# Low parts of 11 weight pairs: from GpSimd to VectorE, in program order

## The chip, the cores and the metric

One Trainium2 chip, a program on all 8 of its cores, each core with its own rows of the sequence and no traffic between cores. The time is in device microseconds (us) of the slowest core. A measurement is the median of several runs.

## The reference

A hybrid decoder block in float32 (SEQ 2048, D_MODEL 1024, one layer) and a final RMSNorm:

```python
h = rms_norm(x, norm_g[layer])
proj = h @ w_in[layer]
u_ssm, z_ssm, q, k, v, z_attn, q_mem, z_mem, gate_logits = jnp.split(proj, split_at, axis=-1)
y = s5_ssm(u_ssm, ...)
y = jax.nn.gelu(y)
y = y * jax.nn.sigmoid(y @ w_glu[layer] + b_glu[layer])
o_ssm = y * jax.nn.silu(z_ssm)
...
o_attn = o_attn * jax.nn.silu(z_attn)
...
o_mem = o_mem * jax.nn.silu(z_mem)
...
merged = (gates[:, :, 0] * (o_ssm @ w_br_ssm[layer])
          + gates[:, :, 1] * (o_attn @ w_br_attn[layer])
          + gates[:, :, 2] * (o_mem @ w_br_mem[layer]))
x = x + merged @ w_out[layer]
```

`s5_ssm` is a complex diagonal state-space scan over the sequence. `o_attn` comes from three groups of heads with causal sliding windows at dilations 1, 4 and 16, `o_mem` from an attention into 256 memory rows.

## The kernel before, in words

**Products in three passes.** Every float32 product is made on TensorE from two parts of each operand: a high part (rounded to the matmul's own float32 form) and a low part, what the rounding left. Each product is three matmuls, high by high, high by low, low by high (`three_pass`, lines 1652 to 1654). So every weight tile has to be split before it is used: ScalarE rounds it (`high`, line 749, `rgh<-w_raw`), and then the low part is the difference (`rgl<-w_raw,rgh`).

**Weight pairs and beats.** Weights come in pairs of 128-column tiles, 1 MB, loaded by SP into two raw buffers `w_raw`. Five pairs stay in SBUF for the first phase, in which all eight chunks of the sequence are projected. The second phase is a list of 48 beats (`BEATS`), one pair each: 0 to 2 the queries, 3 to 6 the keys and values, 7 and 8 the queries of the memory attention, 9 to 12 its keys and values, 13 to 22 and on the silu paths, gates and the rest. The pair of a beat is split into one of two buffers `rgh`/`rgl` while earlier beats run. A beat has 2 to 6 units of 24 matmuls. A 2-unit beat is some 6 us of matmuls at full clock, and other work of TensorE stands between beats.

**The order on each engine is written out by hand**, as one loop over the beats per engine. In beat b:

- SP first loads the pair of beat b+3 (`load_pair`, line 461). Its wait, `wait_split`, is for the low part of the pair that used the same raw buffer, that of beat b+1, which is made in beat b-1. Behind it in SP's queue stand the reversed bias rows (`load_mirrored`, line 578, beats 0 to 4; it waits for an earlier bias turn on TensorE) and the inputs of the next state-space chunk (`load_v`, lines 595, 597 and 600, the last one `v_w`).
- TensorE makes the units of the beat. Then follow, where the beat has them, the chunk inputs (`chunk_inputs`, line 1862, twelve chunks in beats 2 to 10, numbers 5, 6 and 7 in beat 6, then one a beat), the bias turn (lines 1840, 1844, 1849), the attention over the last probabilities, the turn of probabilities (`turn_probabilities`, lines 1948, 1950, 1951, in beats 7, 9, 11, 13) and the next scores (lines 1913, 1919, in beats 6, 8, 10, 12).
- ScalarE evicts the units, makes the high part of the pair of beat b+2 (it has to wait for the last unit of beat b, which used the same buffer), evicts the chunk inputs (lines 923, 925), splits normalised rows (line 785), and in beats 6, 8, 10 and 12 makes the exponentials (line 954).
- VectorE scales the normalised rows (line 1167), weighs the chunk inputs (`weigh_chunks`, lines 1413 and 1418: eight products and four sums per chunk), makes the low part of the pair of beat b+2 unless GpSimd does (`low`, line 1150), makes the low part of normalised rows (line 1172), the bias table (lines 1386 to 1398), and in beats 6, 8, 10 and 12 the biased scores and their minimum (`negate_and_min`, lines 1489 and 1491).
- GpSimd makes the low parts that `POOL_AT` names (line 725): in beats 2 to 12, so those of the pairs of beats 4 to 14. It has nothing else to do there but one memset.

The place in VectorE's loop:

```python
                for v in chunks_at(b):
                    weigh_chunks(v)
                low(b + N_STAY + 2)
                for what, j in JOB_BEATS.get(b, []):
                    if what not in ("recip", "scale"):
                        job_step(what, j)
                if 1 <= b <= len(ATT):
                    bias_table(b - 1)
                if b in A_AT and A_AT.index(b) < 4:
                    negate_and_min(A_AT.index(b))
```

`on_pool(i)` tells if a pair's low part is GpSimd's; `wait_split` waits for the count of finished low parts of the engine that makes it (`w_lo` or `w_lo_pool`).

Of the kernel before, what the change touches and what calls it, by code (L numbers as in the profile page):

```python
# [118 lines left out]
GELU_AT = 25  # L119
SPLIT_AT = (32, 33, 34)  # L120

POOL_AT = tuple(range(2, 13))


def build_program(nc, x_all, w_all, w_glu, gains, b_gate, b_glu, ssm_lam, ssm_b, ssm_c, ssm_d, rel_bias, buckets,
# [238 lines left out]
    def on_pool(i):  # L364

        return i - N_STAY - 2 in POOL_AT

# [1892 lines left out]
```

## Time and profile before

| what | us |
|---|---|
| median of 3 runs | 765.36 |
| lowest and highest of them | 760.8 and 766.48 |
| the profiled execution, its slowest core (core 5), first to last instruction | 777.6 |
| the same execution, core 3 | 763.5 |
| the same execution, fastest core (core 2) | 748.4 |

A run's time also has what lies around the span of the instructions. The profiled execution is another one than the three runs, and its cores differ in the granted clock of TensorE, so rows of it are compared within one core. On core 5 TensorE is busy for 742.5 of 777.6 us, VectorE 485.7, ScalarE 346.2, GpSimd 54.2.

How to read rows: a timeline row is the start, the duration, the engine (SPq is SP's queue of DMA issues), the line of the kernel, the operation, what is written from what, the shapes and the count of merged instructions. In square brackets stands the idle time of the engine in front of it and what ended it. PE is TensorE, DVE VectorE, ACT ScalarE, POOL GpSimd.

### The profile page before, as it was taken

The page shows a single profiled execution, that of the slowest core. Times are in us where ns is not written, and L with a number is a line of the kernel's source. Part 1 is how long each engine was busy: PE and PEld are TensorE (multiplying, and loading weights), DVE is VectorE, ACT ScalarE, POOL GpSimd, SP SyncE. Part 2 cuts the span into 40 slices and gives each one's busy share as a digit, 9 for nine tenths or more (in the row PEclk, how much of TensorE's full clock was granted, in tenths as well). Part 3 has the DMA queues.
Part 4 walks back from the last instruction along what each step waited for, and adds up shares of the span by engine and source line. Part 5 has one row for each costly group of instructions (what it writes and reads, how often), then busy time and mean ns, then how long its engine had stood idle before and what let it go on. Part 6 is the DMA issues. An engine that isn't in the chain of part 4 may idle for free.

```text
span 777.6 us, 13287 instructions; the slowest of 8 cores (748.4 to 777.6 us)
## 1 busy us (share of the span) xinstructions
PE 742.5 (95%) x5524; PEld 714.5 (92%) x5524; DVE 485.7 (62%) x792; ACT 346.2 (45%) x581; POOL 54.2 (7%) x18
## 2 busy tenths in 40 slices
PE   7899999999999987969999999999999999989995
PEld 7799999999999987959989989999999999889995
DVE  4989978978897574545667623532321335977764
ACT  6750662643636342313365444431323467453353
POOL 0000000000000002231124450000000000000000
PEclk9999999999999988877888879976666788899998
DMA  8661454756467597464536446848831634378751
GB/s 252 210 220 55 135 143 97 203 137 150 86 180 200 174 257 177 124 154 148 156 113 197 140 123 198 211 140 227 240 113 28 197 91 174 113 257 294 251 183 55
DMA packets 110056, 128.41 MB, mean 165 GB/s; under 512 B 30823, under 2 KB 97163, under 8 KB 101676
## 3 DMA queue, kind: packets, MB, share of 16 engines
q1 hardware_dynamic: 109996, 127.56, 56.4%
q8 instruction: 44, 0.72, 0.4%
q14 instruction: 16, 0.13, 0.1%
HBM read 99.44 MB, written 28.10 MB: 164 GB/s over the span
## 4 chain that ended last, share of the span: by engine, by line
PE 77%; DMA 7%; DVE 5%; ACT 4%; SPq 3%; issue 3%; DVEq 0%; ACTq 0%
PE bank L1652 19%; PE bank L1653 19%; PE bank L1654 19%; PE bank L1862 4%; DMA v_w<-rot_d 3%; DMA w_raw<-w_all 2%; PE bank L1897 2%; PE bank L1896 2%; ACT rgh L749 2%; DVE rgl L1150 1%; PE bank L1926 1%; SPq L595 1%; DMA mirrored<-bias_d 1%; PE bank L1984 1%; DMA gate_d<-gst 1%
## 5 line engine op out<-in xcount | busy, mean ns | idle before, releaser
L1150 DVE TENSOR_TENSOR rgl<-w_raw,rgh 128x2048 fp32r<-128x2048 f32 (+1 forms) x37 | 83.2, 2248 | 115.6 <-ACT rgh L749 115.3
L1652 PE MATMUL bank<-h1h,w1h 128*128 128x256 f32 x512 | 148.1, 289 | 4.3 <-DVE w1l L1142 3.2
L1653 PE MATMUL bank<-h1l,w1h 128*128 128x256 f32 x512 | 145.5, 284 | 0.0
L1654 PE MATMUL bank<-h1h,w1l 128*128 128x256 f32 x512 | 145.4, 284 | 0.0
L1652 PE MATMUL bank<-hoh,rgh 128*128 128x256 f32 x432 | 136.9, 317 | 2.9 <-DVE rgl L1150 2.2
L1653 PE MATMUL bank<-hol,rgh 128*128 128x256 f32 x432 | 130.1, 301 | 0.0
L1654 PE MATMUL bank<-hoh,rgl 128*128 128x256 f32 x432 | 129.8, 301 | 0.0
L749 ACT ACTIVATE rgh<-w_raw 128x2048 fp32r<-128x2048 f32 (+1 forms) x48 | 90.2, 1880 | 33.9 <-PE bank L1654 26.3
L1652 PEld LDWEIGHTS bank<-h1h,w1h 128*128 128x128 f32 x512 | 98.7, 193 | 6.7 <-issue 6.5
L1652 PEld LDWEIGHTS bank<-hoh,rgh 128*128 128x128 f32 x432 | 93.1, 216 | 7.3 <-issue 3.6
L1653 PEld LDWEIGHTS bank<-h1l,w1h 128*128 128x128 f32 x512 | 98.9, 193 | 0.0
L1654 PEld LDWEIGHTS bank<-h1h,w1l 128*128 128x128 f32 x512 | 98.8, 193 | 0.0
L1653 PEld LDWEIGHTS bank<-hol,rgh 128*128 128x128 f32 x432 | 92.9, 215 | 2.7 <-issue 2.3
L1654 PEld LDWEIGHTS bank<-hoh,rgl 128*128 128x128 f32 x432 | 92.6, 214 | 0.0
L725 POOL TENSOR_TENSOR rgl<-w_raw,rgh 128x2048 fp32r<-128x2048 f32 x11 | 51.7, 4697 | 407.6 <-ACT rgh L749 407.6
L1413 DVE TENSOR_TENSOR v_t<-bank,v_w 128x224 f32<-128x224 f32 x96 | 32.7, 382 | 36.6 <-ACT uown L925 36.6
L1158 DVE TENSOR_REDUCE x_sqs<-sq 128x256 f32<-128x2048 f32 x12 | 45.8, 3818 | 15.0 <-ACT sq L758 15.0
L1862 PE MATMUL bank<-v_u,v_m 128*128 128x256 f32 x96 | 31.0, 481 | 10.8 <-DMA v_w<-rot_d 10.8
L1652 PE MATMUL bank<-oh,rgh 128*128 128x256 f32 x128 | 36.3, 284 | 2.1 <-issue 2.1
L1652 PE MATMUL bank<-w1h,h1h 128*128 128x256 f32 x128 | 36.6, 286 | 0.0
L1654 PE MATMUL bank<-oh,rgl 128*128 128x256 f32 x128 | 36.2, 283 | 0.0
L1653 PE MATMUL bank<-ol,rgh 128*128 128x256 f32 x128 | 36.2, 283 | 0.0
(323 smaller groups left out, 1628.1 us busy)
## 6 DMA issues: line engine op xcount, KB each, us to landing
w_raw<-w_all SPq DMA_DIRECT2D x50, 1024.0 KB, 6.9
xb<-x_all SPq DMA_DIRECT2D x12, 1024.0 KB, 6.4
u_d<-ev SPq DMA_DIRECT2D x16, 384.0 KB, 4.8
v_u<-u_d SPq DMA_DIRECT2D x48, 128.0 KB
ca_d<-ca SPq DMA_DIRECT2D x8, 384.0 KB, 3.2
rot_d<-rot SPq DMA_DIRECT2D x8, 384.0 KB, 3.0
m_d<-m SPq DMA_DIRECT2D x8, 384.0 KB, 4.0
toep_d<-kpad SPq DMA_DIRECT2D x64, 48.0 KB, 2.6
```

Source lines behind the costliest of these rows:

```text
L595: sp.dma_start(v_u[:, i, e, :], src).then_inc(done, 16)
L725: nc.gpsimd.tensor_tensor(lo, w_raw[:, i % 2, :, 0:kt, :], hi.bitcast(F32), ALU.subtract).then_inc(w_lo_pool, 1)
L749: nc.scalar.activation(pair_parts(i)[0][:, :, 0:kt, :], w_raw[:, i % 2, :, 0:kt, :], ACT.Copy).then_inc(w_hi, 1)
L1150: nc.vector.tensor_tensor(lo, w_raw[:, i % 2, :, 0:kt, :], hi.bitcast(F32), ALU.subtract).then_inc(w_lo, 1)
L1158: nc.vector.tensor_reduce(x_sqs[:, :], sq[:, :, :].rearrange("p k c -> p c k"), AX.X, ALU.add).then_inc(x_red, 1)
L1413: ins = nc.vector.tensor_tensor(v_t[:, e, 2 * g:2 * g + 2, :, :], val[:, 2 * g:2 * g + 2, :, :], w[:, g, :, :].unsqueeze(2).to_broadcast(( ...
L1652: nc.tensor.matmul(out, ah, bh, start=(start and n == 0), stop=False)
L1653: nc.tensor.matmul(out, ah, bl, start=False, stop=False)
L1654: mm = nc.tensor.matmul(out, al, bh, start=False, stop=(stop and n == len(pairs) - 1))
L1862: mm = nc.tensor.matmul(psum[3 + a][:, NC * e:NC * (e + 1)], v_m3[:, i, g, :], v_u[:, i, g, :], start=True, stop=True)
L1896: nc.tensor.matmul(out, ca3[:, g, :], xs[:, TG * o + g, :], start=True, stop=False)
L1897: mm = nc.tensor.matmul(out, toep3[:, g, :], uown[:, TG * o + g, :], start=False, stop=True)
```

## The change

`POOL_AT` becomes empty. `on_pool` is then false for every pair, so GpSimd makes no low part, `low` on VectorE makes all 48 in the place shown above, and every `wait_split` counts the same counter.

```diff
-POOL_AT = tuple(range(2, 13))
+POOL_AT = ()
```

## Rows read from the trace of the kernel before

**Rows 1.** Cores: span and mean granted TensorE clock.
```profile
core 3: 763.5 us, clock 0.940
core 5: 777.6 us, clock 0.885
```

**Rows 2.** Core 5: costliest groups (busy, mean ns); line 1150 (count: min/median/max ns).
```profile
L725 POOL TENSOR_TENSOR rgl<-w_raw,rgh 128x2048 fp32r<-128x2048 f32 x11 | 51.7, 4697 | 407.6 <-ACT rgh L749 407.6
...
L1150 DVE TENSOR_TENSOR rgl<-w_raw,rgh x37: 1758/2292/2294, 259.9 to 760.3; 128x2048 fp32r<-128x2048 f32 x34, 128x1536 fp32r<-128x1536 f32 x3
```

**Rows 3.** Windows, cores 3, 3, 5: PE, PEld, DVE, ACT, POOL busy, clock, DMA.
```profile
373.00:458.00 85.00, 80.87 (x639) 74.71 (x640) 53.38 (x123) 43.87 (x110) 35.59 (x8) 1.00 0.48 149
...
301.00:307.00 6.00, 5.25 (x16) 4.54 (x17) 2.66 (x7) 0.75 (x4) 3.85 (x1) 0.50 0.88 281
...
299.00:302.00 3.00, 2.80 (x7) 2.27 (x8) 0.28 (x1) 0.37 (x2) 3.00 (x1) 0.50 0.96 249
```

**Rows 4.** Core 3, timeline of VectorE: scale and split, beats 3 and 7.
```profile
322.23 6.91 DVE L1167 SCALAR_TENSOR_TENSOR xb<-xb,g_in,rinv 128x256 f32<-128x256 f32 x8 [11.42 <-ACT rinv L773]
...
334.05 6.38 DVE L1172 TENSOR_TENSOR hpl<-xb,hph 128x2048 fp32r<-128x2048 f32 x1
...
407.51 3.25 DVE L1167 SCALAR_TENSOR_TENSOR xb<-xb,g_in,rinv 128x256 f32<-128x256 f32 x8
...
416.36 2.28 DVE L1172 TENSOR_TENSOR hml<-xb,hmh 128x2048 fp32r<-128x2048 f32 x1
```

**Rows 5.** Core 3, timeline of GpSimd, beat 3.
```profile
321.48 4.59 POOL L725 TENSOR_TENSOR rgl<-w_raw,rgh 128x2048 fp32r<-128x2048 f32 x1 [16.63 <-ACT rgh L749]
```

**Rows 6.** Core 5, timeline of VectorE: the split of beat 3.
```profile
331.70 2.28 DVE L1172 TENSOR_TENSOR hpl<-xb,hph 128x2048 fp32r<-128x2048 f32 x1
```

**Rows 7.** Timeline of TensorE, core 3; the last row is core 5's.
```profile
301.75 3.78 PE L1862 MATMUL bank<-v_u,v_m 128*128 128x256 f32 x8 [3.69 <-DMA v_w<-rot_d]
...
341.23 0.99 PE L1844 MATMUL bank<-mirrored,perm 128*128 128x192 f32 x2 [4.62 <-DVE bias L1395]
...
355.08 0.79 PE L1862 MATMUL bank<-v_u,v_m 128*128 128x256 f32 x1 [5.53 <-DMA v_w<-rot_d]
...
387.51 0.70 PE L1862 MATMUL bank<-v_u,v_m 128*128 128x256 f32 x2 [0.96 <-DMA v_w<-rot_d]
...
408.39 0.82 PE L1948 MATMUL bank<-ident,tsc 128*128 128x128 f32 x6
...
420.14 0.38 PE L1652 MATMUL bank<-hmh,rgh 128*128 128x256 f32 x1
...
428.95 1.04 PE L1948 MATMUL bank<-ident,tsc 128*128 128x128 f32 x8
...
446.52 0.33 PE L1950 MATMUL bank<-ident,tsc 128*128 128x128 f32 x1 [0.34 <-ACT tsc L954]
...
299.20 3.17 PE L1862 MATMUL bank<-v_u,v_m 128*128 128x256 f32 x7 [3.90 <-DMA v_w<-rot_d]
```

**Rows 8.** Core 3, timeline of SP's queue, beat 6.
```profile
377.20 0.34 SPq L461 DMA_DIRECT2D w_raw<-w_all  x1
```

**Rows 9.** Core 3, timeline of VectorE: weighing and minimum, beats 6 to 10.
```profile
399.20 0.69 DVE L1413 TENSOR_TENSOR v_t<-bank,v_w 128x224 f32<-128x224 f32 x2 [5.02 <-ACT uown L925]
...
404.87 0.68 DVE L1489 SCALAR_TENSOR_TENSOR tsc<-bank,bias 128x512 f32<-128x512 f32 x1
...
423.56 0.68 DVE L1489 SCALAR_TENSOR_TENSOR tsc<-bank,bias 128x512 f32<-128x512 f32 x1
...
430.05 0.69 DVE L1413 TENSOR_TENSOR v_t<-bank,v_w 128x224 f32<-128x224 f32 x2 [3.76 <-ACT uown L925]
...
443.26 0.55 DVE L1489 SCALAR_TENSOR_TENSOR tsc<-bank,bias 128x384 f32<-128x384 f32 x1
```

**Rows 10.** Core 3, timeline of ScalarE: an exponential, a high part.
```profile
408.13 0.49 ACT L954 ACTIVATE tsc<-tsc,stat 128x256 f32<-128x256 f32 x1
...
427.84 1.91 ACT L749 ACTIVATE rgh<-w_raw 128x2048 fp32r<-128x2048 f32 x1
```

## The prediction, made before the changed kernel ran

> **What bounds the kernel now.** I first set the cores beside each other [rows 1]. Core 5, whose page is shown, ran at a mean granted clock of 0.885 and took 777.6 us; core 3 is the longest of those near 0.94, at 763.5 us, 1.9 us under the median of the runs (765.36). I work on core 3: the change's terms come from its rows and are added to 763.5, and the sum is then carried over to 765.36 as a difference. Next the costliest groups and the low part's own line [rows 2]: GpSimd makes 11 of the 48 low parts of this phase at 4.70 us each on core 5 (4.6 on core 3), and the same form on VectorE takes 2.29 us. Then the stretch in which they lie [rows 3]: from 373 to 458 us TensorE is busy for 80.9 of 85 us at full clock, VectorE 53.4, ScalarE 43.9, GpSimd 35.6. So TensorE is the bound, VectorE has 31 us free in sum, and the question is not throughput but order: what on VectorE now starts later, and whether TensorE waits for it. For that I followed the timelines of the queues from beat to beat.
>
> Program order decides. In beat b VectorE does: pending normalisation (scale), the weighing of chunk results, the low part of the pair of beat b+2, job splits, bias table, score minimum. Today the low part in beats 2 to 12 is skipped there; after the change everything behind it waits for it, and SP's next weight load (which waits for the low part) comes later or sooner with it. The counters of finished low parts are worked out from the same list, so the change does what it says.
>
> **Part 1, beats 3 and 4: what the change takes away.** GpSimd's low part in beat 3 runs 321.48 to 326.07 [rows 5]. VectorE's scale of eight instructions takes 6.91 us beside it and 3.25 us where GpSimd is idle; the split of beat 3 takes 6.38 us beside GpSimd's part of beat 4, that of beat 7 2.28 us alone [rows 4]. On core 5 the first of these kept its 2.28 us as well [rows 6], so the gain differs by core. On core 3 TensorE then idles 4.62 us for the bias table that stands behind the split [rows 7]. With nothing on GpSimd: scale 322.2 to 325.5, weighing 5.0 us (eight products and four sums, as from 399.20, with the bias table of 0.7 in front of 404.87 [rows 9]) to 330.5, the new low part to 332.8, split to 335.0, bias table (0.7) to 335.7. TensorE is ready for that at 336.6, so it starts at 336.6 for 341.2: 4.6 us gained. The next stall, 5.53 us at 355.08, is a load that SP issues only after this bias turn [rows 7], so it moves along whole and keeps the gain. The 1 MB weight load that waits for this low part is issued at 332.9 and no longer soon after 326.07, and may run into that chunk load: gain 0 to 4.6; I take 4.6.
>
> **Part 2, beat 6: one load behind the low part.** In beat 5 the weighing of chunk 4 ends at 377.8; GpSimd had made the low part beside it, and SP went on at 377.20 [rows 8]. VectorE's low part now runs 377.8 to 380.1, so SP goes on 2.9 us later with the weights and the inputs of chunk 6 behind them. TensorE already idles 0.96 us for their last load, until 387.51 [rows 7], so there is no slack: 2.9 us lost (0, if the load lands sooner beside other neighbours; 2.9 at most).
>
> **Part 3, beats 6 to 11: a chain through the score minimum.** Times are those of before, with parts 1 and 2 left out; the starts are in [rows 9], ScalarE's in [rows 10], TensorE's in [rows 7].
> Beat 6: weighing 399.2 to 404.2, low part to 406.5, bias table, so the minimum starts at 407.2 instead of 404.87. ScalarE's last exponential ends 3.75 us behind that start, at 410.95 (408.62). TensorE turned these probabilities from 408.39; now the second half waits and ends at 411.9 for 409.4: 2.5 us.
> Beat 7: scale 409.8 to 413.1, weighing to 418.7 (ScalarE, whose evictions and high part wait behind the exponentials, feeds it 2.3 us later), low part to 421.0, split of the memory rows to 423.2 for 418.6. TensorE's beat 9 needs that split; 2.4 us late by itself it would start at 422.5 (420.14), so it waits 0.7 us more: 3.2 in sum.
> Beat 8: weighing 423.2 to 428.2, low part to 430.5, minimum from 430.5 for 423.56, seven us late. The exponentials end at 434.3; the turn that began at 428.95 ends at 435.3 for 430.0: 5.3 in sum. SP's loads for chunk 10 wait for the low part of beat 7, five us later than now, so they land some five us later too; the late turn behind that chunk covers it.
> Beat 9: ScalarE's high part 434.8 for 427.84, weighing 436.9 (430.05) to 441.9, low part to 444.2.
> Beat 10: high part to 443.4, weighing 444.2 to 449.2, low part to 451.5, minimum from 451.5 for 443.26. Exponentials end at 454.6, and the turn of 446.52 comes 8.2 us late; beat 12 starts behind it.
> Beats 11 and 12: VectorE has no weighing left, so both low parts (4.2 us behind ScalarE's start of the high part, 6.5 with GpSimd) are there sooner than now: nothing. After that no wait is added, and later loads are issued by events that move along, so 8.2 us stay to the end. From below this is 2.5 us (only the first minimum counts), from above 11 low parts in a row, 25.2 us; I take the chain.
>
> **Part 4, the clock.** New unbroken gaps of TensorE: 3.9 us in beat 6, about 1.5 in beat 7, 3.0 in beat 9 (for chunk 10's loads) and 2.3 in beat 11. In the rows of before, a gap of 3.69 us is followed by six us at a granted 0.50 (1.2 of 2.4 GHz) on core 3, one of 3.90 us by three us at 0.50 and then full clock on core 5 [rows 3, 7], while gaps of about 1 us left the clock at 1.00 from 373 to 458. Three us at half clock are 1.5 us of work, six are 3.0. The gap in beat 6 is like those two: 1.5. That of beat 9 is nearer to them than to 1 us, and of its 1.5 the chain behind beat 10 takes up about 0.3: 1.2. The other two are nearer to 1 us: 0. So 2.7, of 0 to 9.
>
> **Sum on core 3:** -4.6 + 2.9 + 8.2 + 2.7 = +9.2 us, 763.5 to 772.7; carried to the median, 765.4 + 9.2 = 774.6, told as 775.
>
> **The rivals.**
> *The relief wins (not slower).* The low part on VectorE is 2.3 us shorter, and the hold of part 1 is gone. This decides if the late minimum of beat 6 is the only one that reaches TensorE, that is if VectorE's gaps in front of the weighings (5.02 and 3.76 us [rows 9]) swallow the later low parts. Then -4.6 + 2.5 = -2.1, 763 with the load of part 2 hidden; with the first minimum hidden too, and the half-clock stretch that follows the 4.62 us stall gone (3.0, as priced below), -7.6, some 757.8. Against it: the turn of 408.39 starts with the exponentials not yet ended, and VectorE's chain of two beats (weighing and low part twice, minimum, with ScalarE's 6 us between) is about 21 us where TensorE's two beats take 19. The Trainium skill speaks for this rival: Perfetto Trace Analysis, section Optimizing GPSIMD Operations, says to prefer other engines since GpSimd is generally slower; the duration rows agree, the program order is what stands against it. By that rule alone the time would fall to some 761 (the 4.6 us of part 1).
> *The load collision.* The displaced weight load of part 1 holds up the next chunk's load and the 4.6 us are given back there: +13.8, 779. For it: TensorE already waits for exactly that load. Against: the bias turn, and with it SP's chunk loads, come only from 336.6 on, when the weight load of 332.9 has had some us to itself.
> *The clock takes all.* All four gaps are followed by a stretch at 0.50, some by six us: parts 1 to 3 make 6.5, and 5 to 9 us for the clock make 777 to 781. For it: they stand behind one another in one stretch. Against: TensorE works for 19 us between them.
>
> **How the numbers follow.** Forecast 0.50 (its own range 769 to 778), relief wins 0.22, load collision 0.11, clock 0.17. A measurement of this kernel can tell about 1%, 7.7 us, from no change: under 757.7 is faster, over 773.0 slower. Of the relief 0.06 lies at or below 757.7, the other 0.16 within; of the forecast 0.17, where a term of part 2 or 4 falls away, lies within, 0.33 above; the other two lie above. So faster 0.06, same 0.33, slower 0.61. The range from 764 to 783 leaves out the lower end of the relief and the sum of all the worst bounds.
>
> **What would show it.** Right: the split in beat 3 at 2.28 us on every core, and no 4.6 us stall in front of the bias turn; 48 low parts on VectorE at 2.29 us; the minimum of beat 8 about seven us and that of beat 10 about eight us later against TensorE's beats; idle TensorE in front of the three turns of probabilities, ended by ScalarE's exponentials; a stall near 3.9 us in front of chunk 6. Wrong: the turns start as early as before (then part 3 is the step that failed), the stall in front of chunk 3 grows by what the bias turn gained (part 1), or the granted clock stays at 1.00 through beats 6 to 12 with the gaps there (part 4).

## The result, and the profile after

The changed kernel takes 773.12 us (median of 4 runs, 772.53 to 775.32); four runs of the kernel before (the three above and one more) have a median of 765.92, 7.2 us less. The ratio is 1.0119 with a 95% interval of 1.0081 to 1.0157, so the change costs some 9 us (6 to 12). The forecast was +9.2 us and 775.

The cores of the changed kernel, span and mean granted clock (the slowest, and the one worked on so far):

```profile
core 3: 768.1 us, clock 0.941
core 5: 770.8 us, clock 0.940
```

Against [rows 1] no core stands out by its clock now, and the slowest is close to the others. In the execution of before, cores 4 and 5 ran at a lower clock than the rest, as cores did in some runs of other kernels too, so means over cores below take its cores 0 to 3, 6 and 7 (and all eight of every other kernel), and ratios, unlike medians, leave such runs out, so that a ratio is not the quotient of two medians.

The low part's line on core 5 of the changed kernel:

```profile
L1150 DVE TENSOR_TENSOR rgl<-w_raw,rgh x48: 1751/2292/2293, 263.4 to 752.9; 128x2048 fp32r<-128x2048 f32 x45, 128x1536 fp32r<-128x1536 f32 x3
```

All 48 low parts are VectorE's, at the same 2.29 us [rows 2]. The change does what it says.

VectorE of the changed kernel, core 3 (timeline; the scale and the split of beat 3, the low part of beat 5, then the low part and the first score instruction of beats 6, 8 and 10):

```profile
317.68 3.26 DVE L1167 SCALAR_TENSOR_TENSOR xb<-xb,g_in,rinv 128x256 f32<-128x256 f32 x8 [9.14 <-ACT rinv L773]
...
328.06 2.28 DVE L1172 TENSOR_TENSOR hpl<-xb,hph 128x2048 fp32r<-128x2048 f32 x1
...
364.51 2.28 DVE L1150 TENSOR_TENSOR rgl<-w_raw,rgh 128x2048 fp32r<-128x2048 f32 x1
...
394.83 2.28 DVE L1150 TENSOR_TENSOR rgl<-w_raw,rgh 128x2048 fp32r<-128x2048 f32 x1
397.70 0.68 DVE L1489 SCALAR_TENSOR_TENSOR tsc<-bank,bias 128x512 f32<-128x512 f32 x1
...
418.59 2.28 DVE L1150 TENSOR_TENSOR rgl<-w_raw,rgh 128x2048 fp32r<-128x2048 f32 x1
420.79 0.69 DVE L1489 SCALAR_TENSOR_TENSOR tsc<-bank,bias 128x512 f32<-128x512 f32 x1
...
439.55 2.28 DVE L1150 TENSOR_TENSOR rgl<-w_raw,rgh 128x2048 fp32r<-128x2048 f32 x1
441.75 0.55 DVE L1489 SCALAR_TENSOR_TENSOR tsc<-bank,bias 128x384 f32<-128x384 f32 x1
```

Scale and split have their short durations, 3.26 for 6.91 and 2.28 for 6.38 [rows 4]. In beats 8 and 10 the low part ends just where the scores begin, in beat 6 the bias table stands between; before, the scores followed the weighing (and that table) [rows 9].

TensorE of the changed kernel, core 3 (timeline; inputs of chunks 1 to 3, the bias turn of beat 4, then each stall of beats 6 to 12):

```profile
314.58 1.89 PE L1862 MATMUL bank<-v_u,v_m 128*128 128x256 f32 x8
...
326.55 1.99 PE L1862 MATMUL bank<-v_u,v_m 128*128 128x256 f32 x8
...
331.15 1.57 PE L1844 MATMUL bank<-mirrored,perm 128*128 128x192 f32 x4 [2.60 <-DVE bias L1395]
...
341.92 2.59 PE L1862 MATMUL bank<-v_u,v_m 128*128 128x256 f32 x8 [1.96 <-DMA v_w<-rot_d]
...
376.53 3.05 PE L1862 MATMUL bank<-v_u,v_m 128*128 128x256 f32 x8 [3.24 <-DMA v_w<-rot_d]
...
400.28 0.66 PE L1948 MATMUL bank<-ident,tsc 128*128 128x128 f32 x4 [1.10 <-ACT tsc L954]
...
413.82 0.35 PE L1652 MATMUL bank<-hmh,rgh 128*128 128x256 f32 x1 [0.78 <-DVE hml L1172]
421.00 1.99 PE L1862 MATMUL bank<-v_u,v_m 128*128 128x256 f32 x8 [1.20 <-DMA v_w<-rot_d]
423.38 0.66 PE L1948 MATMUL bank<-ident,tsc 128*128 128x128 f32 x4 [0.39 <-ACT tsc L954]
...
432.97 1.99 PE L1862 MATMUL bank<-v_u,v_m 128*128 128x256 f32 x8 [1.86 <-DMA v_w<-rot_d]
...
443.97 0.33 PE L1950 MATMUL bank<-ident,tsc 128*128 128x128 f32 x1 [0.72 <-ACT tsc L954]
```

Two of the same rows in the kernel before, core 3, that the prediction did not have (inputs of chunks 1 and 2):

```profile
319.13 1.89 PE L1862 MATMUL bank<-v_u,v_m 128*128 128x256 f32 x8
...
333.69 2.92 PE L1862 MATMUL bank<-v_u,v_m 128*128 128x256 f32 x8 [2.67 <-DMA v_w<-rot_d]
```

Read each fence from its own 314.58 and 319.13, since the executions reach that point at different times. The bias turn comes 16.57 us behind it for 22.10 (341.23 in [rows 7]): 5.5 us sooner. From beat 6 on, more idle time than in [rows 7] stands ahead of chunk 6, the turns of probabilities and beat 9.

ScalarE's first exponentials of beats 6 and 8 in the changed kernel, core 3 (timeline):

```profile
399.13 0.51 ACT L954 ACTIVATE tsc<-tsc,stat 128x256 f32<-128x256 f32 x1 [7.51 <-DVE stat L1491]
...
422.23 0.51 ACT L954 ACTIVATE tsc<-tsc,stat 128x256 f32<-128x256 f32 x1 [9.84 <-DVE stat L1491]
```

The same two in the kernel before, core 3:

```profile
406.31 0.51 ACT L954 ACTIVATE tsc<-tsc,stat 128x256 f32<-128x256 f32 x1 [5.32 <-DVE stat L1491]
...
425.00 0.51 ACT L954 ACTIVATE tsc<-tsc,stat 128x256 f32<-128x256 f32 x1 [5.43 <-DVE stat L1491]
```

ScalarE has nothing to do for 7.5 and 9.8 us, 2.2 and 4.4 more than before, and waits for the minimum: the chain goes VectorE, ScalarE, TensorE.

Windows of the changed kernel, core 3 (columns as in [rows 3]):

```profile
343.00:346.00 3.00, 3.00 (x13) 2.71 (x12) 0.00 (x0) 0.71 (x1) 0.00 (x0) 0.53 0.95 269
...
373.00:458.00 85.00, 72.12 (x542) 63.78 (x541) 60.00 (x106) 39.07 (x96) 0.00 (x0) 0.98 0.48 141
...
377.00:380.00 3.00, 3.00 (x11) 2.48 (x10) 1.66 (x5) 0.75 (x4) 0.00 (x0) 0.55 0.77 204
...
420.00:426.00 6.00, 3.95 (x23) 3.16 (x24) 3.45 (x5) 3.54 (x11) 0.00 (x0) 1.00 0.61 172
...
433.00:436.00 3.00, 3.00 (x22) 2.51 (x23) 2.96 (x5) 1.07 (x5) 0.00 (x0) 1.00 0.15 33
```

From 373 to 458 us TensorE is busy for 72.1 of 85 us, where it was 80.9. VectorE has 60.0 of 85, so it is still no bound by its sum. Behind the gap at chunk 6 the clock is at 0.55.

**Marks.** So that many kernels can be compared, take the start of some TensorE instructions behind the start of chunk 1's inputs, as the mean over cores. The column of before is in us, the others are the difference from it (negative: earlier; E1 to E9 are the experiments, E2 and E8 by their first profiles).

| mark | before | after | E1 | E2 | E3 | E4 | E5 | E6 | E7 | E8 | E9 |
|---|---|---|---|---|---|---|---|---|---|---|---|
| chunk 2 | 13.77 | -1.7 | +0.3 | -1.6 | -1.6 | -1.6 | -1.4 | -0.5 | -1.9 | -2.0 | -2.0 |
| bias turn, beat 4 | 22.10 | -5.5 | 0.0 | -5.5 | -5.5 | -5.5 | -5.5 | -4.1 | -5.5 | -5.5 | -5.5 |
| chunk 3 | 34.43 | -6.0 | -0.1 | -5.8 | -5.3 | -4.3 | -4.5 | -3.6 | -5.1 | -9.0 | -9.1 |
| chunk 5 | 58.40 | -5.9 | -0.2 | -5.6 | -5.1 | -4.1 | -4.4 | -3.4 | -4.7 | -5.3 | -10.0 |
| chunk 6 | 66.82 | -2.8 | +2.5 | -5.8 | -6.0 | -5.0 | -1.5 | -0.5 | -1.6 | -6.2 | -11.0 |
| chunk 7 | 74.40 | -0.9 | +4.1 | -5.8 | -6.1 | -5.2 | -1.5 | +1.6 | +0.5 | -6.3 | -11.1 |
| turn, beat 7 | 87.70 | +0.4 | +5.4 | -5.8 | -4.9 | -5.1 | -0.3 | +2.8 | +1.8 | -6.3 | -11.1 |
| turn, beat 9 | 107.44 | +4.0 | +8.9 | -6.2 | -1.5 | -3.2 | +3.3 | +6.2 | +5.7 | -6.7 | -11.5 |
| turn, beat 11 | 124.48 | +7.3 | +12.3 | -6.5 | +2.1 | -2.1 | +6.7 | +9.8 | +8.7 | -7.1 | -11.8 |
| fold (first of line 1871) | 136.61 | +8.3 | +14.1 | -6.2 | +2.7 | -1.0 | +6.9 | +11.0 | +9.9 | -6.9 | -11.5 |

Read the column of after downwards: 5.5 to 6 us are gained by chunk 5, 3.1 are lost at chunk 6 and 1.9 behind it, and 9.2 between chunk 7 and the fold. Two executions of one kernel differ too: the second profile of E2 has -5.5 at the bias turn again, but -4.6 at chunk 5, -4.3 at chunk 7 and -3.9 at the fold, and that of E8 -7.7 at the fold. So a single mark behind chunk 3 is good to some 2 us, and steps between two marks are safer (chunk 7 to fold: -0.5 and +0.4 for E2).

### The profile page after: what moved, and what is told of

Read it like the earlier page. It is cut to its first block, busy times and chain, and to the rows that moved or that the text cites. A ratio compares the mean times of both kernels' runs of the same rounds, so it can differ in the third digit from the quotient of the medians.

```text
span 770.8 us, 13285 instructions; the slowest of 8 cores (762.0 to 770.8 us)
## 1 busy us (share of the span) xinstructions
PE 719.4 (93%) x5524; PEld 691.3 (90%) x5524; DVE 506.2 (66%) x803; ACT 345.1 (45%) x581; POOL 2.6 (0%) x7
## 4 chain that ended last, share of the span: by engine, by line
PE 68%; DVE 11%; DMA 8%; ACT 6%; issue 4%; SPq 3%; DVEq 0%; ACTq 0%
PE bank L1652 18%; PE bank L1653 17%; PE bank L1654 17%; DMA v_w<-rot_d 3%; DVE rgl L1150 2%; ACT rgh L749 2%; PE bank L1862 2%; PE bank L1897 2%; PE bank L1896 2%; DMA w_raw<-w_all 2%; DVE v_t L1413 1%; DMA g_in<-gains 1%; DVE t L1418 1%; PE bank L1926 1%; DMA mirrored<-bias_d 1%
## 5 line engine op out<-in xcount | busy, mean ns | idle before, releaser
L1150 DVE TENSOR_TENSOR rgl<-w_raw,rgh 128x2048 fp32r<-128x2048 f32 (+1 forms) x48 | 108.3, 2256 | 120.5 <-ACT rgh L749 120.2
L1652 PE MATMUL bank<-hoh,rgh 128*128 128x256 f32 x432 | 133.7, 309 | 4.2 <-DVE rgl L1150 3.5
L1653 PE MATMUL bank<-hol,rgh 128*128 128x256 f32 x432 | 127.1, 294 | 0.0
L1654 PE MATMUL bank<-hoh,rgl 128*128 128x256 f32 x432 | 126.7, 293 | 0.0
L1652 PEld LDWEIGHTS bank<-hoh,rgh 128*128 128x128 f32 x432 | 88.6, 205 | 8.1 <-DVE rgl L1150 4.3
L1653 PEld LDWEIGHTS bank<-hol,rgh 128*128 128x128 f32 x432 | 88.2, 204 | 2.8 <-issue 2.5
L1654 PEld LDWEIGHTS bank<-hoh,rgl 128*128 128x128 f32 x432 | 87.9, 203 | 0.0
L1158 DVE TENSOR_REDUCE x_sqs<-sq 128x256 f32<-128x2048 f32 x12 | 45.8, 3820 | 11.7 <-ACT sq L758 11.7
L1862 PE MATMUL bank<-v_u,v_m 128*128 128x256 f32 x96 | 28.6, 449 | 14.6 <-DMA v_w<-rot_d 14.6
L1862 PEld LDWEIGHTS bank<-v_u,v_m 128*128 128x128 f32 x96 | 20.4, 224 | 19.3 <-DMA v_w<-rot_d 15.8
```

Source lines behind the costliest of these rows:

```text
L1150: nc.vector.tensor_tensor(lo, w_raw[:, i % 2, :, 0:kt, :], hi.bitcast(F32), ALU.subtract).then_inc(w_lo, 1)
L1158: nc.vector.tensor_reduce(x_sqs[:, :], sq[:, :, :].rearrange("p k c -> p c k"), AX.X, ALU.add).then_inc(x_red, 1)
L1652: nc.tensor.matmul(out, ah, bh, start=(start and n == 0), stop=False)
L1653: nc.tensor.matmul(out, ah, bl, start=False, stop=False)
L1654: mm = nc.tensor.matmul(out, al, bh, start=False, stop=(stop and n == len(pairs) - 1))
L1862: mm = nc.tensor.matmul(psum[3 + a][:, NC * e:NC * (e + 1)], v_m3[:, i, g, :], v_u[:, i, g, :], start=True, stop=True)
```

## The experiments

Kernels that share a chip job are compared with the same runs of before. E1 to E4 shared one job, E5 to E8 a second; the last three runs shared a third.

**E1, give GpSimd the parts of beats 3 and 4 back.** The gain at the start should vanish and the loss behind it stay.

```diff
-POOL_AT = ()
+POOL_AT = (3, 4)
```

> GpSimd makes the low parts of beats 3 and 4 again, VectorE the other nine. Theory (the hold between the two engines in beats 3 and 4 is what the change takes away): the split of beat 3 takes 6.4 us again and the bias turn of beat 4 comes 5.5 to 6 us later than in the changed kernel, and since beats 6 to 11 keep their order the whole is slower than the changed kernel by about that: 773.1 + 5.5 = 779, ratio to the kernel before 1.018 to 1.022. Rival (the early part of the difference is the displaced weight load, not the hold): 773, ratio 1.012 or less.

Measured 781.82 us, ratio 1.0206 (1.0175 to 1.0238). The bias turn is back at 22.1 us and everything behind it 5 to 6 us later than after. VectorE of this kernel, core 3 (timeline):

```profile
318.39 6.91 DVE L1167 SCALAR_TENSOR_TENSOR xb<-xb,g_in,rinv 128x256 f32<-128x256 f32 x8 [8.76 <-ACT rinv L773]
...
330.22 6.37 DVE L1172 TENSOR_TENSOR hpl<-xb,hph 128x2048 fp32r<-128x2048 f32 x1
```

GpSimd of the same stretch:

```profile
317.65 4.59 POOL L725 TENSOR_TENSOR rgl<-w_raw,rgh 128x2048 fp32r<-128x2048 f32 x1 [315.47 <-ACT rgh L749]
329.94 4.50 POOL L725 TENSOR_TENSOR rgl<-w_raw,rgh 128x2048 fp32r<-128x2048 f32 x1 [7.70 <-ACT rgh L749]
```

GpSimd's second part ends at 334.44, the split at 336.59: 2.15 us later, nearly its whole 2.28. It started 0.28 us after GpSimd and made next to no progress beside it.

**E2, only the parts of beats 3 and 4 (and 2) on VectorE**, the other half of the split.

```diff
-POOL_AT = ()
+POOL_AT = tuple(range(5, 13))
```

> VectorE makes the low parts of beats 2, 3 and 4 alone, GpSimd those of beats 5 to 12 as before. Theory: the relief of beats 3 and 4 stays (5.5 to 6 us), none of the cost in beats 6 to 11 comes: 765.9 - 5.7 = 760, ratio 0.990 to 0.995. Rival (the relief is given back later, as chunk loads and minimum have their own limits): 764 to 766, ratio 0.998 to 1.000.

Measured 762.29 us, ratio 0.9932 (0.9899 to 0.9965): the gain of 5.5 us is there at the bias turn and most of it stays: -6.2 at the fold, and -3.9 in the second profile, where about -6 was expected again. The change is a good one in beats 2 to 4 and a bad one in beats 5 to 12.

**E3, all parts on VectorE, but SP issues the chunk loads of beats 6 to 9 ahead of the weight pair.** If part 2 is right, the stall at chunk 6 goes, and with it the half clock; the chain through the minimum stays.

```diff
-                if b + N_STAY + 3 < NPAIR:
+                if b + N_STAY + 3 < NPAIR and b not in (6, 7, 8, 9):
                     load_pair(b + N_STAY + 3)
...
                     if 1 <= v < NV - 1:
                         load_v(v + 1)
+                if b in (6, 7, 8, 9):
+                    load_pair(b + N_STAY + 3)
```

> The changed kernel, but in beats 6 to 9 SP issues the chunk inputs ahead of the weight pair that waits for the low part. Theory (part 2: the chunk load stood behind that wait): no stall of 3 to 5 us in front of chunk 6, no stretch at half clock behind it, shorter waits for chunks 10 and 11; 4 to 6 us off the changed kernel, 767 to 769, ratio 1.002 to 1.006. Rival (the load is late for the contention of the transfers, not for its issue): the stall stays, 772 to 774, ratio 1.010 or more.

Measured 769.8 us, ratio 1.0047 (1.0016 to 1.0078). TensorE at chunks 6 and 7 of this kernel, core 3 (timeline):

```profile
372.26 1.89 PE L1864 MATMUL bank<-v_u,v_m 128*128 128x256 f32 x8
379.74 1.89 PE L1864 MATMUL bank<-v_u,v_m 128*128 128x256 f32 x8
```

No stall, and 7.48 us from one chunk to the next where the changed kernel takes 9.19 on this core (9.5 over the cores). The waits for loads at chunks 10 and 11 are gone too. But from chunk 7 to the fold 8.8 us are still lost, so not to loads: TensorE idles 6.6 us there for ScalarE's exponentials (mean over cores, 0.2 before).

**E4, E3 with the low part behind the score minimum in beats 6, 8 and 10.** VectorE has the same instructions, in another order. If its occupancy were the cause, nothing would change.

```diff
-                low(b + N_STAY + 2)
+                if b not in (6, 8, 10):
+                    low(b + N_STAY + 2)
...
                 if b in A_AT and A_AT.index(b) < 4:
                     negate_and_min(A_AT.index(b))
+                if b in (6, 8, 10):
+                    low(b + N_STAY + 2)
```

> As the run with the chunk inputs first, and in beats 6, 8 and 10 VectorE makes the low part behind the score minimum, not in front of it: the same instructions, another order. Theory (part 3: the chain runs through the minimum): the turns of probabilities of beats 7, 9 and 11 come 2.3, about 3 and about 5 us earlier than in that run, the whole 4 to 5 us less, 763 to 765, ratio 0.996 to 1.000. Rival (the 25 us more of work on VectorE cost, wherever they stand): no difference to that run, 767 to 769.

Measured 763.68 us, ratio 0.9964 (0.9936 to 0.9992). The turn of beat 11 comes 2.1 us earlier than before, where E3 had it 2.1 later; from chunk 7 to the fold 4.2 us are lost for 8.8. Counted from chunk 7, the turns of beats 7, 9 and 11 start 1.3, 2.7 and 5.2 us sooner than in E3, the first 2.2 sooner at its end, where 2.3, 3 and 5 were expected (the marks themselves give 0.3, 1.7 and 4.3, as E4 has lost 1 us more by chunk 3). So the order of low part and minimum makes about half of that loss. The rest is in smaller waits, most of them of TensorE on VectorE. Two of them on core 3 of E4, in front of beat 9 and behind the turn there (timeline of TensorE):

```profile
408.87 0.36 PE L1657 MATMUL bank<-hmh,rgh 128*128 128x256 f32 x1 [0.78 <-DVE hml L1174]
...
418.62 0.39 PE L1657 MATMUL bank<-hmh,rgh 128*128 128x256 f32 x1 [0.42 <-DVE rgl L1152]
```

What holds TensorE there is the split of beat 7, which stands behind that beat's low part, and the moved low part itself.

**E5, the changed kernel with filler in the gap.** Twelve 128x128 products of `ones`, whose result nothing reads, run ahead of chunk 6's inputs, so that TensorE is not idle through.

```diff
+                        if early[t // 2] == 6:
+                            pe.wait_ge(bias_done, 10)
+                            for _ in range(12):
+                                nc.tensor.matmul(psum[7][:, 0:P], ones[:, :], ones[:, :], start=True, stop=True)
                         chunk_inputs(early[t // 2])
```

> The changed kernel with twelve 128x128 matmuls on constants, into a bank that is free then, in front of the inputs of chunk 6 in beat 6 (some 3 us, results unused). Theory (part 4: the 3 to 5 us gap there is followed by a stretch at half clock): the clock stays at 1.00 behind the gap, chunk 7 follows chunk 6 after 7.6 us and not 9.5, and the whole is about 1.9 us less than the changed kernel: 771, ratio 1.007 to 1.012. Rival (the clock costs nothing, as VectorE's chain is the bound behind it): chunk 7 moves, the turns of probabilities don't, ratio 1.010 to 1.014 as the changed kernel.

Measured 773.07 us, ratio 1.0056 (1.0031 to 1.0081): below the 1.007 to 1.012 that was expected, though the interval reaches into it. Its job's kernel before was at 768.1. A window behind the gap, core 3:

```profile
387.00:390.00 3.00, 3.00 (x24) 2.87 (x23) 2.23 (x6) 0.75 (x4) 0.00 (x0) 1.00 0.66 155
```

Full clock where the changed kernel has 0.55, and chunks 6 and 7 stand 7.6 us apart again, not 9.5. The wait for the load itself is still there (in this kernel, too, chunk 6 is 2.9 us later against chunk 5 than before). So the clock behind this gap is worth 1.9 us. In this profile 1.5 us of the early gain are missing already at chunk 3, so the marks behind the gap are only 0.6 (chunk 7) to 1.4 us (fold) better than after's. The 1.9 us rest on the step from chunk 6 to chunk 7, not on the ratio, which differs from that of after by more than that.

**E6 and E7, one of the two early parts on GpSimd** (each timed once). They tell apart which hold counts: GpSimd's part of beat 3 beside the scale, or that of beat 4 beside the split.

```diff
-POOL_AT = ()
+POOL_AT = (3,)
```

> GpSimd makes the low part of beat 3 alone, VectorE the other ten. If the hold of the scale (3.7 us in beat 3) is what counts: bias turn of beat 4 at 20 to 21 us behind the inputs of chunk 1, where the changed kernel has 16.6 and the one before 22.1. If the hold of the split counts: 16.6 to 18.

```diff
-POOL_AT = ()
+POOL_AT = (4,)
```

> GpSimd makes the low part of beat 4 alone, VectorE the other ten. VectorE's split then begins before GpSimd's part, so by the theory (whoever starts second is held) the split keeps 2.28 us, GpSimd's part takes about 6, and the bias turn stays at 16.6 us behind the inputs of chunk 1; if the split is held whatever comes first, it takes 6.4 us and the bias turn comes near 21.

E6: 778.06 us. The scale takes 6.90 us on core 3, but VectorE has one low part of 2.28 less ahead of the bias table, so the bias turn comes at 18.0: 3.64 - 2.28 = 1.4 us later than after. Chunk 2 is late again (13.3), and the pair is loaded early again. E7: 773.48 us. GpSimd of E7, core 3 (timeline):

```profile
334.28 5.99 POOL L725 TENSOR_TENSOR rgl<-w_raw,rgh 128x2048 fp32r<-128x2048 f32 x1 [332.10 <-ACT rgh L749]
```

VectorE of E7, core 3:

```profile
331.37 2.28 DVE L1150 TENSOR_TENSOR rgl<-w_raw,rgh 128x2048 fp32r<-128x2048 f32 x1
333.57 2.28 DVE L1172 TENSOR_TENSOR hpl<-xb,hph 128x2048 fp32r<-128x2048 f32 x1
```

Here the split began 0.71 us before GpSimd, keeps its 2.28, and GpSimd pays: 5.99 for 4.6. The bias turn stays at 16.6. So of the 5.5 us, 4.1 are the split that came second in before, and 1.4 the scale, less the low part that VectorE now makes itself. The kernel before holds this test too: on its cores 4 and 5 the split began first ([rows 6] has core 5's), and GpSimd paid. GpSimd of core 5:

```profile
332.31 6.09 POOL L725 TENSOR_TENSOR rgl<-w_raw,rgh 128x2048 fp32r<-128x2048 f32 x1 [8.58 <-ACT rgh L749]
```

The bias turn comes at 18.0 and 18.2 on these two cores, E6's place, so they had less to gain. The Trainium skill, SBUF — State Buffer, section Who interferes with whom, says that a VectorE instruction with two SBUF inputs contends with a GpSimd instruction that reads SBUF, and that "Issue order, not op shape, decides who blocks": the trace agrees, with 6.37 on VectorE in E1 and 5.99 on GpSimd in E7.

**E8, the best of both:** E2, with SP's chunk loads first in beats 6 to 9 as in E3, and in beats 3 and 4 the next chunk's load ahead of the reversed bias rows (which wait for the bias turn).

```diff
-POOL_AT = ()
+POOL_AT = tuple(range(5, 13))
...
+                if b in (3, 4):
+                    load_v(b - 1)
                 if b + 1 < len(ATT):
                     load_mirrored(b + 1)
...
-                    if 1 <= v < NV - 1:
+                    if 1 <= v < NV - 1 and b not in (3, 4):
```

> VectorE makes the low parts of beats 2 to 4, GpSimd those of beats 5 to 12; SP issues the chunk inputs ahead of the weight pair in beats 6 to 9 and ahead of the bias rows in beats 3 and 4. Theory (the loads are late for what stands in front of them in SP's queue): on top of the 5.9 us of the run with the early parts alone, the stall of 2 to 5 us in front of chunk 3 goes with the half clock behind it, and those of some 1 us in front of chunks 6 and 10: 753 to 757, ratio 0.983 to 0.989. Rival (the transfer itself is late): 760, ratio 0.991 to 0.995.

Measured 756.06 us, ratio 0.9844 (0.9801 to 0.9886). Yet its marks are hardly better than E2's: chunk 3 comes 9.0 us sooner than before, chunk 5 only 5.3. TensorE of E8, core 3 (timeline), in between:

```profile
350.86 0.58 PE L1656 MATMUL bank<-hoh,rgh 128*128 128x256 f32 x1 [3.78 <-ACT k L918]
```

ScalarE of E8, core 3, at that time:

```profile
348.62 1.91 ACT L762 ACTIVATE sq<-xb 128x2048 f32<-128x2048 f32 x1 [17.46 <-DMA xb<-x_all]
350.44 0.64 ACT L918 ACTIVATE k<-bank 128x256 f32<-128x256 f32 x2
```

This stall of TensorE is 1.5 to 5.9 us over the cores. The key eviction (`k`) that TensorE needs stands behind the squares of the memory rows, and ScalarE stands idle 17 us until their rows land, which SP loads behind the chunk inputs and the bias rows. In E2 TensorE's stall at chunk 3 lies in front of this place.

**E9, E8 with that load ahead of the reversed bias rows of its beat**, in one job with E2 and E8 again.

```diff
                 if b in (3, 4):
                     load_v(b - 1)
+                if b == 4:
+                    load_x(JOB_MEM)
                 if b + 1 < len(ATT):
                     load_mirrored(b + 1)
...
-                if b == 4:
-                    load_x(JOB_MEM)
```

> As the version before, but SP issues the load of the memory job's rows ahead of the reversed bias rows, so 2 to 5 us sooner. Theory: the 1.5 to 3.8 us stall of TensorE in beat 4, ended by ScalarE's key eviction, comes from ScalarE standing in that job's squares until the rows land; it falls to under 1 us on most cores, and chunk 4 comes 7 to 8.5 us earlier than in the kernel before, where it was 5.3; ratio 0.978 to 0.984 if the gain stays. Rival: the rows land no sooner since the neighbouring loads take the bandwidth, and chunk 4 stays at 5 to 6 us.

> The same version with SP's loads reordered. Its marks at the fold were 0.7 us better than those of the simpler version, its end 1.7 us worse, and its timed ratio better by 0.9 per cent. Theory A: the two kernels differ by no more than 0.3 per cent on one chip (the better ratio came from the other chip or job). Theory B: the reordered loads give something that the one profile did not show, and the ratio is again below 0.988.

> The same kernel as the one with only the parts of beats 3 and 4 on VectorE, timed on one chip with the two versions that follow. Theory: ratio to the kernel before 0.990 to 0.995, as when run alone; the marks 5.5 us earlier at the bias turn and about 6 us earlier at the fold and the end.

Measured in this job: E2 0.9926 (0.9889 to 0.9963), E8 0.9899 (0.9866 to 0.9931), E9 752.2 us and 0.9847 (0.9801 to 0.9893). E8 and E2 are within 0.3% of each other, so most of the 0.9% between their first ratios did not come again. In E9 the squares start sooner; ScalarE, core 3:

```profile
341.81 1.91 ACT L762 ACTIVATE sq<-xb 128x2048 f32<-128x2048 f32 x1 [12.27 <-DMA xb<-x_all]
343.63 0.64 ACT L918 ACTIVATE k<-bank 128x256 f32<-128x256 f32 x2
```

On six of the eight cores the stall at the key eviction is gone (1.6 us are left on core 0, 0.6 on core 6). The marks keep what chunk 3 gained, add 0.9 up to chunk 5 and 0.9 at chunk 6, where the 0.96 us stall of [rows 7] is gone too, and stand at -11.5 at the fold. That is more than the 7 to 8.5 us expected at chunk 4 (-10.1). The timed gain, 1.5% or 11.7 us (8 to 15), agrees, though the ratio stands just above the 0.978 to 0.984 expected. E9 beats both kernels.

## Why the prediction was right, and where a step was off

**Part 1, -4.6 predicted, -5.5 at the bias turn and -5.9 at chunk 5 measured.** The mechanism is the predicted one: E1 brings the loss back, E6 and E7 divide it between scale and split. The size was off because I kept the time at which TensorE is ready for the bias turn (336.6) as it was. On core 3 before, chunk 2 waits 2.67 us for its own load. SP's pair load, which used to run beside that load, now waits for VectorE's later low part, and chunk 2 comes 1.7 us sooner. So TensorE is there earlier, still idles 2.6 us for the bias table, and starts when VectorE is done. VectorE's chain had been worked out to end at 335.7, that is 16.57 us behind 319.13, and 16.57 is what every core shows within 0.02: it, and not TensorE's 336.6, is the end of this term. "No 4.6 us stall" was right, no stall would have been wrong. The collision that I gave a chance of 0.11 did not come: chunk 3 keeps the gain. But its stall does not move along whole on every core: on core 3 it falls from 5.53 to 1.96 us, while the mean goes only from 3.7 to 3.3. No run tells why.

**Part 2, +2.9 predicted, +3.1 measured.** SP's queue of the changed kernel, core 3 (timeline):

```profile
366.82 0.35 SPq L461 DMA_DIRECT2D w_raw<-w_all  x1
...
415.16 0.64 SPq L600 DMA_DIRECT2D v_w<-rot_d  x1
```

The pair load of beat 6 goes out just behind the end of the low part (364.51 + 2.28 = 366.79). That is 52.24 us behind chunk 1's inputs, for 58.07 before [rows 8]: 5.8 sooner, while TensorE is 8.7 sooner on this core. The difference, 2.9, is the step. The stall in front of chunk 6 is 3.0 to 4.9 us over the cores, 3.9 in the mean, as forecast. E3 shows that the place in SP's queue makes the wait.

**Part 3, +8.2 predicted.** Measured from chunk 7's mark (-0.9), the turns of beats 7, 9 and 11 start 1.3, 4.9 and 8.2 us late; the first is then held inside too, and is 2.2 late at its end (2.5 predicted). The first scores of beats 6, 8 and 10 on VectorE come 2.2, 6.6 and 8.7 us late (mean over cores, from the same mark), where the working had 2.3, 6.9 and 8.2. Up to the fold another 1.0 is added, of which 0.5 is the second wait inside the turn of beat 11; the prediction had that turn start late and go through. E4 shows half of this chain to be the order of the low part and the minimum.

**Part 4, 1.5 in beat 6 and 1.2 in beat 9 predicted.** Beat 6 was right in kind and near in size: 1.9, by the marks of chunks 6 and 7 and by E5. Beat 9's 1.2 is the step that failed: chunk 10's gap is 1.2 us on core 3, not 3.0, and the clock stays at 1.00 there (the window from 420). A half-clock stretch behind it shows on core 5 alone, whose gap is 2.78. TensorE of core 5 in the changed kernel (timeline), chunk 6 and chunk 10:

```profile
382.54 2.93 PE L1862 MATMUL bank<-v_u,v_m 128*128 128x256 f32 x6 [4.84 <-DMA v_w<-rot_d]
...
429.60 3.40 PE L1862 MATMUL bank<-v_u,v_m 128*128 128x256 f32 x8 [2.78 <-DMA v_w<-rot_d]
```

Windows behind these two gaps, core 5:

```profile
382.00:386.00 4.00, 3.46 (x9) 2.84 (x9) 0.91 (x3) 0.37 (x2) 0.00 (x0) 0.50 0.76 210
429.00:432.00 3.00, 2.40 (x6) 1.94 (x7) 1.49 (x3) 2.54 (x10) 0.00 (x0) 0.51 0.70 199
```

The last of chunk 10's loads in the kernel before, core 3 (timeline of SP's queue):

```profile
420.07 0.73 SPq L600 DMA_DIRECT2D v_w<-rot_d  x1
```

It was issued 100.94 us behind chunk 1's inputs, and in the changed kernel 100.58 (415.16), which against TensorE's lead of 4.8 us at chunk 7 is 4.5 us late, near the five worked out. But chunk 10 starts 5.8 us behind that issue where it was 7.0 (107.99 - 100.94), so the loads were faster, and TensorE itself was 3 us late. Why they were faster was not tried.

**Sum.** By the marks -5.9 + 3.1 + 1.9 + 9.2 = +8.3 at the fold, for 9.2 forecast. The ends of the profiled executions stand at +9.9, but the 1.6 behind the fold is no finding: two profiles of E8, the same kernel, differ there by 2.6 us. The too small gain of part 1 (1.3) and the clock of beat 9 (1.2) make the forecast 2.5 too high, the 1.0 missing in part 3, 0.4 in part 4's first gap and 0.2 in part 2 make it 1.6 too low: that the sum is off by only 0.9 is in part luck. And it is the mean that bears it out, not core 3, whose rows it used: with the smaller stall of chunk 3 chunk 5 comes 8.7 us sooner there, and the fold is only 3.0 late. The rival that the relief wins fell by E2 and E3: the relief is real and 1.3 us larger than thought at chunk 5, but VectorE's gaps do not swallow the later low parts.

## What to carry to other kernels

An instruction that is slower on a side engine (4.6 us on GpSimd for 2.29 on VectorE) can still belong there, if on the fast engine it stands in order ahead of something that another engine waits for; ask what stands behind it, not how long it takes. Take such a change apart by place: here the moves of beats 2 to 4 brought all of the gain and those of beats 5 to 12 all of the loss, so E2 beats both. When a stall is removed, look at which wait was hidden under it, since E8's early chunk load reached chunk 5 only when the rows behind it were moved too.

## What the runs showed of the hardware that was not expected

- Beside GpSimd's subtraction, VectorE's split does not run slower but waits for nearly all of it: 2.15 us of its work lie behind GpSimd's end in E1. The scale, whose instructions read two tiles and a per-partition factor, is held too (6.9 us for 3.26).
- The gap alone did not tell what clock follows. On core 3 of the changed kernel one of 1.96 us, ahead of 341.92, is followed by a granted 0.53, and one of 1.86 us, ahead of 432.97, by 1.00 (the windows of the first section).
- Chunk 2 starts 1.4 to 1.9 us sooner wherever the 1 MB pair load that waits for beat 3's low part comes later (after, E2 to E5, E7), though its loads begin at the same distance from chunk 1, and as late as before, or nearly, where it does not (E1, E6). On core 3 the pair load moved by 5 us. No run moved that load alone, so the cause is argued.
